# Cross attention by token groups between the tiles of its output projection, in a whole decoder layer

**Profiler page.** The page is one execution under the profiler, slowest core; times in us unless marked ns, Lnnn a source line. Parts: engine busy times, 40 slices in busy tenths (PEclk is TensorE's granted clock), DMA queues, the critical chain, the costliest instruction groups (busy, mean ns, idle before and its releaser), DMA issues.

```text
span 3807.7 us, 53647 instructions; the slowest of 8 cores (3784.0 to 3807.7 us)
## 1 busy us (share of the span) xinstructions
PE 3562.6 (94%) x19784; PEld 1753.1 (46%) x19784; DVE 1503.4 (39%) x2090; ACT 889.2 (23%) x1618; POOL 419.4 (11%) x511
## 2 busy tenths in 40 slices
PE   5999998999999999999855999999999999997998
PEld 2444443566665444444422444444444444443443
DVE  2634211545453222287377644444444430000333
ACT  3612210344444111133465111111111110000111
POOL 1202212000000222111022000000000000000000
PEclk9999999999999999999987999999999999998999
DMA  7236646222112786754545344444444469787664
GB/s 167 95 42 120 108 81 96 27 28 25 18 18 44 130 142 112 154 182 178 122 181 162 60 64 64 64 64 64 65 67 66 67 113 243 204 221 164 225 217 164
DMA packets 443373, 421.47 MB, mean 111 GB/s; under 512 B 250992, under 2 KB 399984, under 8 KB 421744
## 3 DMA queue, kind: packets, MB, share of 16 engines
q0 software_dynamic: 314304, 216.03, 34.2%
q1 hardware_dynamic: 128816, 202.01, 17.5%
HBM read 443.16 MB, written 106.95 MB: 144 GB/s over the span
## 4 chain that ended last, share of the span: by engine, by line
PE 84%; DVE 6%; DMA 4%; issue 3%; POOL 2%; ACT 1%; another core or an unknown queue 0%; DVEq 0%; ACTq 0%; SPq 0%; POOLq 0%
PE ps L770 28%; PE ps L797 15%; PE ps L513 11%; PE ps L652 6%; PE ps L507 5%; PE ps L542 5%; PE ps L550 3%; PE ps L451 3%; PE ps L590 2%; PE ps L691 1%; PE ps L574 1%; DMA RB<-w_fd 1%; DMA RB<-w_in 1%; PE ps L579 1%; POOL sm L1524 1%
## 5 line engine op out<-in xcount | busy, mean ns | idle before, releaser
L513 PE MATMUL ps<-RA,wslot 128*128 128x512 bf16 x2048 | 462.9, 379 | 0.0
L513 PEld LDWEIGHTS ps<-RA,wslot 128*128 128x128 bf16 x2048 | 200.4, 98 | 241.8 <-issue 0.2
L507 PE MATMUL ps<-RB,wslot 128*128 128x512 bf16 x1024 | 243.3, 381 | 2.6 <-DMA wslot<-w_a 2.6
L916 ACT ACTIVATE stb<-ps 128x512 bf16<-128x512 f32 (+1 forms) x320 | 169.7, 535 | 225.2 <-PE ps L579 103.7
L770 PE MATMUL ps<-RB,wslot 128*128 128x512 bf16 x880 | 201.8, 380 | 0.0
L1505 DVE COPY yt<-ps 128x512 f32<-128x512 f32 x16 | 11.1, 691 | 433.6 <-ACT nb L1061 433.6
L1036 ACT ACTIVATE nb<-ps 128x512 f32<-128x512 f32 x88 | 52.7, 599 | 470.5 <-PE ps L770 470.5
L770 PE MATMUL ps<-RA 128*128 128x512 bf16 x704 | 157.1, 382 | 4.5 <-DVE RA L1410 4.5
L770 PE MATMUL ps<-RB,xt 128*128 128x512 bf16 x704 | 157.2, 382 | 2.6 <-DVE xt L1439 2.6
L507 PEld LDWEIGHTS ps<-RB,wslot 128*128 128x128 bf16 x1024 | 100.3, 98 | 123.1 <-issue 5.0
L770 PE MATMUL ps<-RB,RA 128*128 128x512 bf16 x704 | 155.5, 379 | 0.0
(11 more groups left out here) (266 smaller groups left out, 5655.2 us busy)
## 6 DMA issues: line engine op xcount, KB each, us to landing
xt<-x SPq DMA_DIRECT2D x32, 1024.0 KB, 6.1
H<-xt POOLq DMA_DIRECT2D x24, 1024.0 KB, 4.3
xt<-H SPq DMA_DIRECT2D x24, 1024.0 KB, 5.7
wslot<-w_in POOLq DMA_DIRECT2D x47, 512.0 KB, 7.9
HIDT<-stb SPq DMA_DIRECT2D x176, 128.0 KB, 2.0
RA<-HIDT SPq DMA_DIRECT2D x16, 1408.0 KB, 10.3
wslot<-HIDT SPq DMA_DIRECT2D x16, 1408.0 KB, 9.3
RB<-HIDT SPq DMA_DIRECT2D x16, 1280.0 KB, 9.5
```

The costliest lines, as they stand in the source:

```text
L507: ins = pe.matmul(p[:], wy_[:, kc, :], RB[:, act_off + kc * 2048 + tg * TG: act_off + kc * 2048 + (tg + 1) * TG], start=kc == 0, stop=kc == 7)
L513: ins = pe.matmul(p[:], wg_[:, kc, :], ra(kc, tg * TG, TG), start=kc == 0, stop=kc == KC - 1)
L916: act.activation(PT[g % 4][:, c0:TG], PS[bank[("s", h, i)]][:, c0:TG], AF.Exp, scale=SCALE).then_inc(*read_out(("s", h, i)))
```

**Old kernel.**

| | before |
|---|---|
| median of 3 runs, us | 3819.64 |
| profiled execution, us | 3809.2 |
| its slowest core's span, us | 3807.7 |
| PE busy | 3562.6 us (94%) |
| DVE busy | 1503.4 us (39%) |
| ACT busy | 889.2 us (23%) |
| POOL busy | 419.4 us (11%) |
| granted TensorE clock of the 8 cores, mean over the span | 0.976 to 0.98 |

**Computes.**

```python
def cross_attention(n, mem_n, w_q, w_kv, w_out):
    B, S, _ = n.shape
    M = mem_n.shape[1]
    q = (n @ w_q).reshape(B, S, CA_HEADS, CA_HEAD_DIM)
    kv = mem_n @ w_kv
    k = kv[..., :CA_WIDTH].reshape(B, M, CA_HEADS, CA_HEAD_DIM)
    v = kv[..., CA_WIDTH:].reshape(B, M, CA_HEADS, CA_HEAD_DIM)
    s = jnp.einsum('bshd,bmhd->bhsm', q, k).astype(jnp.float32) * (CA_HEAD_DIM ** -0.5)
    p = jax.nn.softmax(s, axis=-1).astype(v.dtype)
    o = jnp.einsum('bhsm,bmhd->bshd', p, v).reshape(B, S, CA_WIDTH)
    return o @ w_out

def reference(...):
        n = rms_norm(h, tm_pre_g[l])                 # 1: token mixing
        y = token_mixer(n, positions, w_in[l], ...)
        h = h + rms_norm(y, tm_post_g[l])
        n = rms_norm(h, ca_pre_g[l])                 # 2: cross attention
        mem_n = rms_norm(mem, mem_norm_g[l])
        y = cross_attention(n, mem_n, w_ca_q[l], w_ca_kv[l], w_ca_out[l])
        h = h + rms_norm(y, ca_post_g[l])
        n = rms_norm(h, ffn_pre_g[l])                # 3: dense SwiGLU, 5632 hidden columns
        y = swiglu(n, w_ffn_gate[l], w_ffn_up[l], w_ffn_down[l])
        h = h + rms_norm(y, ffn_post_g[l])
```

**Patch.** The units of the cross attention go by token group first (idx // 4 is the token group, idx % 4 the head). Queries of token groups 0 and 1 (8 products) and units 0 to 6 are done before the y2 stage; the other 8 query products and units 7 to 15 are spread over the steps of the y2 stage. A step of TensorE is now: transposition of tile t, transposition of unit t + 5, scores of unit t + 7, two of the four banks of tile t + 2's projection, one query product, the other two banks, and the values of unit t + 7. The projection has PSUM banks 0 and 1 in turn for its four products where it had four banks, and the transposition of n2 has banks 4 and 5 where it had four. ScalarE, VectorE and GpSimd follow that order. The query and attention outputs have room for two token groups at a time, the residual tiles and the second half of the query weights lie elsewhere, and the sums of feed-forward weights on GpSimd come behind tiles 11 to 15, their load behind tile 8. The first hidden tiles of the down projection swap two of their three buffers: tile 0 is loaded into the one that comes free first.

```diff
--- before.py
+++ after.py
@@ -226,14 +226,14 @@
     AT0 = 16384
     VST = 130
     VB0 = 24576
-    QT0, OT0, WO0 = 0, 8192, 16384
+    WO0 = 8192
     y_open = [YT[:], W[1][:].bitcast(F32)]
     y_pipe = [YT[:], W[1][:].bitcast(F32)]
     cmpt = YT[:, 0:1024]
     memT = RB[:, 0:4096]
     MEMX = [RB[:, 8192:12288].bitcast(F32), RB[:, 12288:16384].bitcast(F32)]
     CKV = [RB[:, 4096:8192], RB[:, 8192:12288]]
-    CQW = [WX[:], W[1][:]]
+    CQW = [WX[:], RB[:, 24576:28672]]
     gbias = XT[0][:, 0:1024]
     PT = [t[:] for t in SB]
     wspf = wspT[:].rearrange("p a b -> p (a b)")
@@ -242,7 +242,6 @@
     MGT = [W[0][:, 0:2048], W[0][:, 2048:4096], RA[:, 16384:18432], RA[:, 18432:20480]]
     TMJ = [wspf[:, 0:512], wspf[:, 512:1024], eall[:, 0:4, :].rearrange("p a b -> p (a b)"),
            eall[:, 4:8, :].rearrange("p a b -> p (a b)")]
-    RES4 = [XT[0][:], XT[1][:], RA[:, 0:4096].bitcast(F32), RA[:, 4096:8192].bitcast(F32)]
     xslot_cos, xslot_sin = XT[0], XT[1]
 
 
@@ -266,12 +265,14 @@
 
     WD = [[RA[:, 8192:13824], RA[:, 13824:19456], RB[:, 0:5632], RB[:, 5632:11264]],
           [RA[:, 0:5632], RA[:, 21504:27136], RB[:, 16384:22016], RB[:, 22016:27648]]]
-    HTT = [[RA[:, 27136:32768]], [RB[:, 11264:16384], RA[:, 19456:19968]], [W2[:, 0:5632]]]
+    HTT = [[RB[:, 11264:16384], RA[:, 19456:19968]], [RA[:, 27136:32768]], [W2[:, 0:5632]]]
     y_down = [YT[:], RB[:, 27648:31744].bitcast(F32)]
 
     def ra(kc, c0, n):
         return RA[:, kc * 2048 + c0: kc * 2048 + c0 + n]
 
+    Y2J = [ST[i][:].bitcast(BF16)[:, j * 512:(j + 1) * 512] for i in range(2) for j in range(2)]
+
     def wtm_cols(kc, cb):
 
         R, o = (RB, 16384) if cb < 2 else (RA, 0)
@@ -281,6 +282,22 @@
 
     def n1_cols(kc, tg):
         return N1[tg // 2][:, kc * 1024 + tg % 2 * TG: kc * 1024 + tg % 2 * TG + TG]
+
+    def res(t):
+
+        if t % 4 < 2:
+            return XT[t % 4][:]
+        R, o = (RB if t < 8 else RA), 16384 + (t % 4 - 2) * 4096
+        return R[:, o:o + 4096].bitcast(F32)
+
+    def ca_q(idx):
+
+        o = idx // 4 % 2 * 2048 + idx % 4 * 512
+        return RA[:, o:o + 512]
+
+    def ca_o(idx):
+        o = 4096 + idx // 4 % 2 * 2048 + idx % 4 * 512
+        return RA[:, o:o + 512]
 
     def mg_slot(t):
         return t if t < 4 else t % 2
@@ -653,16 +670,16 @@
                                     start=kc == 0, stop=kc == KC - 1)
                 ins.then_inc(*S.ps.one(("tm", t, cb)))
 
-        def co_mm(t):
+        def co_mm(t, cbs):
             if t == 0:
                 pe.wait_ge(*S.wo.at())
-            if t % 4 == 0:
+            if t % 4 == 0 and cbs[0] == 0:
                 for hh in range(4):
-                    pe.wait_ge(*drained(("ct", hh * 4 + t // 4)))
-            for cb in range(4):
-                p = take(("y2", t, cb), 1, cb)
+                    pe.wait_ge(*drained(("ct", t + hh)))
+            for cb in cbs:
+                p = take(("y2", t, cb), 1, cb % 2)
                 for hh in range(4):
-                    ins = pe.matmul(p[:], RA[:, OT0 + hh * 2048 + t * 128: OT0 + hh * 2048 + t * 128 + 128],
+                    ins = pe.matmul(p[:], ca_o(t // 4 * 4 + hh)[:, t % 4 * 128:t % 4 * 128 + 128],
                                     RA[:, WO0 + hh * 2048 + cb * 512: WO0 + hh * 2048 + (cb + 1) * 512],
                                     start=hh == 0, stop=hh == 3)
                 ins.then_inc(*S.ps.one(("y2", t, cb)))
@@ -670,27 +687,25 @@
         def tr_n(name, t, sem):
             pe.wait_ge(*sem.at((name, t)))
             for half in range(2):
-                p = take((name, t, half), 1, 4 + 2 * (t % 2) + half)[:].bitcast(BF16)
+                p = take((name, t, half), 1, 4 + 2 * (t % 2 if name == "n1" else 0) + half)[:].bitcast(BF16)
                 for j in range(8):
                     kc = half * 8 + j
                     ins = pe.transpose(p[:, j * 128:(j + 1) * 128], NB[t % 2][:, kc * 128:(kc + 1) * 128], identb[:])
                 ins.then_inc(*S.ps.one((name, t, half)))
 
-        def cq(blk, tgs):
-            w_ = kview(CQW[blk], KC)
-            pe.wait_ge(*S.cqw[blk].at())
-            for jj in range(2):
-                for tg in tgs:
-                    if blk == 0 and jj == 0:
-                        for half in range(2):
-                            for t in range(tg * 4 + 2, tg * 4 + 4):
-                                pe.wait_ge(*drained(("n1", t, half)))
-                    p = take(("cq", blk * 2 + jj, tg), 1, ring[0] % 4 if blk == 0 and tg < 3 else None)
-                    ring[0] += blk == 0 and tg < 3
-                    for kc in range(KC):
-                        ins = pe.matmul(p[:], w_[:, kc, jj * 128:(jj + 1) * 128], n1_cols(kc, tg),
-                                        start=kc == 0, stop=kc == KC - 1)
-                    ins.then_inc(*S.ps.one(("cq", blk * 2 + jj, tg)))
+        def cq(hh, tg, b):
+
+            w_ = kview(CQW[hh // 2], KC)
+            pe.wait_ge(*S.cqw[hh // 2].at())
+            if hh == 0:
+                for half in range(2):
+                    for t in range(tg * 4 + 2, tg * 4 + 4):
+                        pe.wait_ge(*drained(("n1", t, half)))
+            p = take(("cq", hh, tg), 1, b)
+            for kc in range(KC):
+                ins = pe.matmul(p[:], w_[:, kc, hh % 2 * 128:hh % 2 * 128 + 128], n1_cols(kc, tg),
+                                start=kc == 0, stop=kc == KC - 1)
+            ins.then_inc(*S.ps.one(("cq", hh, tg)))
 
         ring[0] = 0
         for cbs in ((0, 1), (2,)):
@@ -702,51 +717,74 @@
             if t + 2 < NT:
                 tm_mm(t + 2, (3,) if t < 2 else range(4))
             if t == 14:
-                cq(0, range(3))
+                for i in range(4):
+                    cq(i // 2, i % 2, i)
             tr_n("n1", t, S.dn)
 
 
-        ring[0] = 0
-        cq(0, (3,))
-        cq(1, range(4))
-
-        def ca_scores(idx):
-            hh, tg = idx // 4, idx % 4
+        def ca_scores(idx, banks):
+            hh, tg = idx % 4, idx // 4
+            pe.wait_ge(*drained(("cq", hh, tg)))
             for kt in range(2):
-                if kt == 0:
-                    pe.wait_ge(*drained(("cq", hh, tg)))
-                p = take(("cs", idx, kt), 1, 4 + (idx * 2 + kt) % 3)
-                pe.matmul(p[:], KV[:, hh * 256 + kt * 128: hh * 256 + (kt + 1) * 128],
-                          RA[:, QT0 + hh * 2048 + tg * TG: QT0 + hh * 2048 + (tg + 1) * TG],
+                p = take(("cs", idx, kt), 1, banks[kt])
+                pe.matmul(p[:], KV[:, hh * 256 + kt * 128: hh * 256 + (kt + 1) * 128], ca_q(idx),
                           start=True, stop=True).then_inc(*S.ps.one(("cs", idx, kt)))
 
-        def ca_out(idx):
-            for u in range(2):
-                pe.wait_ge(*drained(("co", idx, u)))
-            p = take(("ct", idx), 1, 7)[:].bitcast(BF16)
-            for c in range(4):
-                ins = pe.transpose(p[:, c * 128:(c + 1) * 128], OB[idx % 2][:, c * 128:(c + 1) * 128], identb[:])
-            ins.then_inc(*S.ps.one(("ct", idx)))
-
-        pe.wait_ge(*drained(("kv", 3, 1)))
-        pe.wait_ge(*S.dones.at("ca"))
-        ca_scores(0)
-        for idx in range(16):
-            hh, tg = idx // 4, idx % 4
-            if idx + 1 < 16:
-                ca_scores(idx + 1)
-            po = [take(("co", idx, u), 1, (idx % 2) * 2 + u) for u in range(2)]
+        def ca_v(idx, banks):
+            po = [take(("co", idx, u), 1, banks[u]) for u in range(2)]
             for kt in range(2):
                 pe.wait_ge(*drained(("cs", idx, kt)))
             for c in range(4):
                 o0 = (c % 2) * VST
                 for kt in range(2):
                     ins = pe.matmul(po[c // 2][:, o0:o0 + 129], PT[(idx % 2) * 2 + kt][:, c * 128:(c + 1) * 128],
-                                    kv_v(kt, hh)[:, 0:129], start=kt == 0, stop=kt == 1)
+                                    kv_v(kt, idx % 4)[:, 0:129], start=kt == 0, stop=kt == 1)
             ins.then_inc(*S.ps.one(("co", idx)))
-            if idx > 0:
-                ca_out(idx - 1)
-        ca_out(15)
+
+        def ca_out(idx, b):
+            for u in range(2):
+                pe.wait_ge(*drained(("co", idx, u)))
+            p = take(("ct", idx), 1, b)[:].bitcast(BF16)
+            for c in range(4):
+                ins = pe.transpose(p[:, c * 128:(c + 1) * 128], OB[idx % 2][:, c * 128:(c + 1) * 128], identb[:])
+            ins.then_inc(*S.ps.one(("ct", idx)))
+
+        for i in range(4):
+            cq(2 + i // 2, i % 2, i)
+        pe.wait_ge(*drained(("kv", 3, 1)))
+        pe.wait_ge(*S.dones.at("ca"))
+        ca_scores(0, (4, 5))
+        for idx in range(7):
+            if idx + 1 < 7:
+                ca_scores(idx + 1, (4 + (idx * 2 + 2) % 3, 4 + (idx * 2 + 3) % 3))
+            b = idx % 2 * 2 if idx < 6 else 2
+            ca_v(idx, (b, b + 1))
+            if 0 < idx < 6:
+                ca_out(idx - 1, 7)
+        co_mm(0, range(4))
```

(136 more changed lines are left out.)

**Estimate beforehand.** The prediction took a loop through two engines to pace eight steps of the stage, which VectorE had paced before. A 35 us gain ahead of it against 53 us given back made +18 us: 3834 us, range 3800 to 3862.

**Outcome.** Change in run time: +1.0%.

| | before | after |
|---|---|---|
| median, us | 3816.49 | 3854.52 |
| ratio, 95% interval | | 1.0105 (1.0091 to 1.0118) |
| profiled execution, us | 3809.2 | 3854.46 |
| its slowest core's span, us | 3807.7 (core 1) | 3852.9 (core 6) |
| PE busy | 94% | 92% |

In some executions the cores of one die show a lower clock and take longer; such runs are left out of all ratios here, and where a median would hold them, the other times are given one by one. Those of the kernel before are 3811.8, 3813.4 and 3819.6 us, those of the changed one 3854.5 us three times. The kernel became 1.05% slower, about 40 us, where 18 had been forecast. The forecast of "within 2%" and the direction held; the size was off by more than a factor of two.

A forecast was written before the change was run, and what follows sets the result against it.

The forecast's parts named there:

- within 2%: Whole kernel: the time stays within 2% of the kernel before, chance 0.96; faster by over 2% had 0.01.
- The loop of the first eight steps: Output projection stage: a loop through two engines makes each step 16 us, 6 us more than before, 48 for eight steps.
- The head: Ahead of the stage: 45 us of query and attention work removed, some 10 lost waiting for query weights; gain about 35.
- The later steps: Stage after the eight steps: tied in the same way, projection behind the transposition with two banks; some 5 us more.
- The swapped buffers of the down projection: Down projection's hidden buffers: swapping them changes nothing, as TensorE didn't wait there.
- The strongest way to a slowdown of over 2%: Eight steps: TensorE at half clock, 10 us of matmuls become 20; 80 us more, about 3915; slower by over 2%, 0.03.

**Why the prediction had the direction and missed the size.**

The main cause of the measured 40 us: the attention and query work was moved into the steps of the output projection in an order that made TensorE and ScalarE wait for each other once per step. A step took 16.4 us in the first eight (130.9 us from tile 0 to tile 8), where the kernel before took 9.8 where nothing else delayed it. This is shown: with the query product put behind the projection and the transposition of tile t behind the projection of tile t + 2, and all work left in the same steps, the kernel took 3811.9 and 3814.4 us instead of 3854.5, and the eight steps 97.5 us. The work that was moved did leave the head, the stretch from the first query product to the output projection, 25 us shorter, but the stage lost 63 us, 41 of them by the order.

**The loop of the first eight steps, right.** The prediction said that the transposition, the projection in two halves, the query product between them, ScalarE's squares and the scaling close a loop of 16 us a step. The trace has 16.4 in the mean (14.3 to 18.8), and the query product's 3.45 us stand in the chain of waits in full. Moving only that product behind the projection took the eight steps to 107.2 us and the kernel to 3826 us. The price of the eight steps was forecast at 48 us; by 16.4 - 9.8 it is 52. Of single terms, the 16 transpositions were taken at 1.1 us and took 1.86 in most steps; the kernel before had 1.05 us in some steps and 1.87 in others. The granted clock of the 20 us stretches from 1900 to 2020 us was 0.76 to 0.86. From tile 0 to tile 8 on core 3 it was 0.81, a mean of stretches at its two levels, and 0.95 with the query product and the transposition both moved, and TensorE was busy for 76.3 us there instead of 87.4, some 2 us of it being work that falls behind the last mark. So by this estimate some 9 of the 41 us that the order cost came by way of the clock.

**The head, mis-sized.** The prediction took 45 us of removed work and set 10 us against it for the second half of the query weights, by their old 15.8 us from issue to landing. They took 25.2 us, TensorE waited 21.8, and the head gained 25.4 us instead of 35. The weights left at 1820 us and TensorE came to them at 1824, so that the old 15.8 us would have made it wait about 12. The step that failed is taking the old duration of a transfer for a new moment: the change also moves two residual tiles, which the other queue loads, from behind the attention into just that time. With these two held back the weights landed after 18.4 us, TensorE waited 14.5, the head was 7 us shorter by the median of the cores, and the kernel took 3847.7 us. With the output projection's weights held back instead, which follow on the query weights' own queue, they still took 26.2 us and the head stayed as it was.

**The later steps, mis-sized.** They were given "some 5 us", without a chain of their own. The three steps that no sum of feed-forward weights on GpSimd delays, tile 8 to tile 11, took 16.0, 11.1 and 15.9 us, 43 instead of 3 x 9.8 = 29: 14 us more. This is the second step that failed: a term of 5 us that was not worked out and measured 14. There is no query product in these steps any more. With the transposition behind the projection they took 13.0, 10.0 and 13.7 us, and the last seven steps 88.4 instead of 96.2, so its place ahead of the projection is 6 of the 14 us. The other 7 or 8 weren't taken apart: the last units are still in these steps, and two banks serve the projection. Four banks in place of two for the last four tiles left the seven steps at 95.6, but only one of these three steps had them.

**The weight sums on GpSimd, left out and small.** The prediction gave them no term. They delay the steps behind them to about 13 us in both kernels (five such steps before, four after, as the last sum has no tile behind it), so their new place moves time between the two halves of the stage and is worth about 3 us.

**The swapped buffers of the down projection, put at nothing, which no run tests by itself.** From the scaling of tile 15 to the down projection the kernels differ by 2.1 us, and on core 6 TensorE enters the down projection without a wait in both. The down projection itself took 655.9 us before and 661.0 after on core 6; 3.1 of this is a wait for its weights in the first tile, which other cores have with 0 to 3.0 us, and the median of the eight cores is 656.3 and 657.9 us.

**The sum.** Forecast -35 + 48 + 5 = 18 us. Measured on core 6: -25.4 for the head, +52 for the first eight steps, +14 for the three after them, -3 for the sums, +2 for the rest, which is 40. Of the 22 us over the forecast, 10 are the head, 9 the three later steps and 4 the loop, less 1 for the rest. The strongest way to a slowdown of over 2%, TensorE at half clock throughout the eight steps, didn't come: query products there took 3.45 us, as they do at full clock, the granted clock from tile 0 to tile 8 on core 6 was 0.81, as it was before the change, and the mean clock of the core was 0.970 instead of 0.978.

**What to carry to other kernels.**

When work is moved into the gaps of a stage, write down one step of every in-order engine and look for a loop: here TensorE waited for ScalarE at the head of a step and ScalarE for TensorE's last product at its foot, so everything between was paid in full, and filling gaps of 5 us (67.9 us in 14 waits) made each of eight steps 6.6 us longer. Put first in a step what the other engine needs, and behind it what waits for that engine and the filler, on both engines: of the stage's time the filler's move alone gave back 25 us, the wait's move alone 17, as most of that wait came back as others, and both gave 41. Price every stretch of such a stage with a chain of its own, and a transfer that gets a new time with what runs beside it then.

**What the runs showed of the hardware.**

A load of 1024 KB on GpSimd's queue took 15.8 us (15.7 to 16.1 over eight cores), 25.2 (22.9 to 26.6) with two more 1024 KB tiles issued on the sync engine's queue 9 us later, and 18.4 (16.9 to 19.0) with these held back. With those tiles beside it, 2 x 1024 KB behind it on its own queue made no difference (26.2 us without them against 25.2 with them). That a later neighbour on another queue costs more than a follower on the same one had not been expected.

When the order within a step was changed, TensorE's granted clock changed with it: over eight steps with nearly the same instructions on core 3 it was busy for 87.4 us and idle for 44 at a granted clock of 0.81, and with the query product and the transposition moved busy for 76.3 and idle for 21 at 0.95 (0.90 on core 0, 0.95 on core 6).
